# A decoder layer on one core: expert rows, gates and decay sums placed elsewhere in the trunk, and nine row slots in place of five in the second table pass

## The chip, the cores and the metric

One core of one Trainium2 chip runs the whole layer in one launch. The metric is the device time of one execution in microseconds (us). Five engines work beside each other and meet only at semaphores: PE (TensorE, matrix products), DVE (VectorE), ACT (ScalarE), POOL (GpSimd, here mainly the issuer of indirect gathers) and SP (SyncE, here only an issuer of DMAs).

## The reference

One layer over 1024 tokens of width 1024, float32.

```
h = x @ w_in                      # q,k,v,f of the forgetting attention | q,k,v of the window attention
                                  # | pool | conv (gated) | 4 x 1024 gate logits
c = cumsum(log_sigmoid(f + b_f))  # "decay sums", added to the scores of the forgetting attention
merged = sum over 4 branches of sigmoid(gate_b) * (y_b @ p_b)
x1 = LN(alpha*x + merged @ w_out)
# PEER: per token 8 heads x 16 experts out of 16384, by two top-16 lists of 128 sub-keys
act = gelu(x1 . u_tab[idx]);  out = LN(alpha*x1 + sum_e g_e*act_e * v_tab[idx_e])
```

## The kernel before

**Two ways to the experts.** The 1024 tokens are 8 chunks of 128. For chunks 0 to 4 the rows of `v` (and of `u` for chunks 0 to 3) are fetched by indirect gathers: one gather brings 128 table rows of 4 KB, one for each partition (512 KB), into one slot of `ring`, and DVE uses it once: a dot product for a `u` row (L155), a scaled addition for a `v` row (L158, L161). There are 1152 such rows (`NROW`), in one fixed order. POOL issues all gathers in that order in `gather_rows` (L126); gather n waits until row n - 5 has been used, since `ring` has `NR` = 5 slots. Chunks 5 to 7 (and the `u` side of chunk 4) go through the whole tables as matrix products: a first pass over 128 blocks of `u` (PE, L1738) and a second pass over 128 blocks of `v` (PE, L1775).

**The stages.** They run one after the other, each a block that ends when every engine, POOL's gathers included, is done: (A) `project`, `attention`, `merge` for tokens 0 to 255; `ffn_head`, which turns and scores chunks 0 and 1 and chooses the experts of chunk 0; (B) `project`, `attention`, `merge` for tokens 256 to 1023; `ffn`. In stages B, DVE uses expert rows between its other operations, by lists written out by hand: `PROJ_ROWS` (2 rows at each of 35 places), `ATT_ROWS` (3 at each step of the forgetting attention, 7 at each step of the window attention) and `MERGE_ROWS` (2 and 3 in turn for each of 32 items, then 9 at each of 6 chunks). Before `ffn` 393 rows are used, 56 more beside its scoring, the rest beside the table passes.

**`choose`** (L1354) is the choice of a chunk's experts on DVE, cut into `NT` = 136 steps. Chunk 0 is chosen at the end of `ffn_head`, where POOL then issues the first five gathers. Chunk 1 is chosen inside `project` B, 16 steps at each of the first 6 places and 4 steps at each of the next 10.

**`project`**: 30 weight blocks through PE, ACT empties the banks. DVE gates the convolution's input, sums 31 taps (L489), makes the pooling windows in between, then normalizes. The pooling products `mix_windows` (L396) for groups 0 and 1 stand after block 22, for groups 2 and 3 after block 24, where they wait for `pool_low` 0 and 1 on DVE. The products for the decay (`f_mm`) come after the last block.

**`attention`** begins with the decay: ACT takes abs, exp and log, DVE the running sum and its split into three parts (L966 to L987); the first score product (L815) waits for that. In B the 32 gate items (64 half items, 24 matmuls each) are computed on PE in the gaps of attention, one half item at each of the first 64 steps.

**`merge`** B reads items (projection strips and gates) through three buffers on SP's queue; behind the first three stand the eight `wo` blocks of 512 KB, and the fourth item's load behind those.

**`ffn`**: the place of everything that DVE does beside the rows is given by a row number: `dense_row(u)` says which row stands at block u of the passes (2.9 rows a block in the first, 2.1 in the second). `product(j)` (L1902), which PE needs for blocks 4j to 4j + 3 of the second pass, stands at `dense_row(126 + 4j)`. Its input loads wait for PE to have finished block 4j - 9. From row `VALUES_FROM` on, POOL issues a small gather (L1705) ahead of each of 128 rows. At the end stand the norms of the three dense chunks.

## Time and profile before

| | us |
|---|---|
| median of 3 runs (lowest, highest) | 3799.37 (3798.06, 3823.38) |
| the profiled execution | 3801.12 |
| its span | 3799.3 |
| mean granted TensorE clock | 0.912 |
| busy: PE, DVE, ACT, POOL | 3139.9, 2668.6, 835.2, 1625.7 |
| moved by DMA | 1071.14 MB, 282 GB/s over the span |

The span runs from the first to the last instruction; times in the rows count from its start. Busy time is a sum over stages with different limits, so it is read stage by stage.

### The profile page before, as it was taken

Reading aid. Unit: us, or ns where it says so; the run is one execution under the profiler, and the core shown is the slowest. Engines: PE = TensorE matmul, PEld = TensorE weight load, DVE = VectorE, ACT = ScalarE, POOL = GpSimd, SP = SyncE. Lnnn points to the kernel's source line nnn. Section 1 sums busy time; section 2 is a strip of 40 time slices with the busy share of each in tenths; the row PEclk is TensorE's granted clock in tenths of the full one; section 3 lists DMA queues with packets and bytes.
Section 4 is the critical chain, followed back from the end, with each engine's and each line's share of the span. In section 5 each row is a group of like instructions: output and inputs, shape, how many; then the busy total and the mean of one; then the engine's idle time right before and its main releaser. Section 6 shows DMA issues by size and latency. Waiting matters only on the chain.

```text
span 3799.3 us, 40326 instructions
## 1 busy us (share of the span) xinstructions
PE 3139.9 (83%) x14161; PEld 1731.4 (46%) x14161; DVE 2668.6 (70%) x5156; ACT 835.2 (22%) x2014; POOL 1625.7 (43%) x1321
## 2 busy tenths in 40 slices
PE   6579849855999995874699989999999998889960
PEld 5458526443667663431344444444444443334420
DVE  5655467984777654878689796887957764555677
ACT  6434211102222221210110174462810000000000
POOL 5200002241444433655435343434426567776564
PEclk9779979877999997996899999999999999999985
DMA  9369434352878746986869889989899999999996
GB/s 287 121 234 371 165 117 159 122 172 97 275 260 267 249 177 240 366 327 233 314 234 379 306 302 342 341 326 349 306 408 365 383 353 334 325 342 354 398 361 216
DMA packets 313114, 1071.14 MB, mean 282 GB/s; under 512 B 36688, under 2 KB 63056, under 8 KB 309328
## 3 DMA queue, kind: packets, MB, share of 16 engines
q0 software_dynamic: 170704, 606.75, 44.9%
q1 hardware_dynamic: 101760, 361.13, 25.7%
q10 hardware_dynamic: 40448, 100.68, 7.3%
q8 instruction: 113, 1.85, 0.2%
q14 instruction: 89, 0.73, 0.1%
HBM read 930.53 MB, written 137.89 MB: 281 GB/s over the span
## 4 chain that ended last, share of the span: by engine, by line
PE 17%; DMA 14%; POOL 11%; DVE 6%; issue 4%; ACT 1%; DVEq 0%; ACTq 0%
PE ps L1738 13%; DMA rows<-v,expert_ids 7%; POOL rows L126 7%; DMA rows<-u,expert_ids 4%; POOL hidden_sums L1705 4%; DVE rows L155 2%; DMA h_side_kept<-mixer_state 1%; DVE row_sums L161 1%; PE ps L105 1%; PE ps L106 1%; PE ps L107 1%; DMA mixer_state<-u_t 1%; PE ps L1756 1%; PE ps L1757 1%; DVE shared_64k L1902 0%
## 5 line engine op out<-in xcount | busy, mean ns | idle before, releaser
L126 POOL DMA_INDIRECT rows<-u,expert_ids x512 | 647.9, 1265 | 1231.6 <-DVE hidden_sums L155 714.1
L126 POOL DMA_INDIRECT rows<-v,expert_ids x640 | 749.0, 1170 | 771.3 <-DVE row_sums L161 604.1
L161 DVE SCALAR_TENSOR_TENSOR row_sums<-rows,hidden_sums,row_sums 128x1024 f32<-128x1024 f32 x630 | 796.7, 1282 | 352.7 <-DMA rows<-v,expert_ids 328.7
L1738 PE MATMUL ps<-turned_rows,mixer_state 128*128 128x512 f32 x2048 | 900.9, 599 | 8.1 <-DMA mixer_state<-u_t 7.3
L1775 PE MATMUL ps<-shared_64k 128*128 128x512 f32 x1536 | 678.5, 604 | 41.5 <-DVE shared_64k L1902 35.2
L1738 PEld LDWEIGHTS ps<-turned_rows,mixer_state 128*128 128x128 f32 x2048 | 388.4, 192 | 481.0 <-issue 470.3
L1775 PEld LDWEIGHTS ps<-shared_64k 128*128 128x128 f32 x1536 | 296.7, 194 | 423.3 <-issue 423.3
L155 DVE CUSTOM_DVE_ANT_0 rows<-rows,branches 128x1024 f32<-128x1024 f32 x256 | 311.0, 1219 | 100.2 <-DMA rows<-u,expert_ids 96.4
L105 PE MATMUL ps<-x_hi_t_b,shared_64k 128*128 128x384 f16 x912 | 302.6, 332 | 70.9 <-DMA shared_64k<-w_pairs_kept 52.5
L155 DVE CUSTOM_DVE_ANT_0 rows<-rows,x_first 128x1024 f32<-128x1024 f32 x256 | 304.6, 1220 | 33.7 <-DMA rows<-u,expert_ids 30.7
L106 PE MATMUL ps<-x_lo_t_b,shared_64k 128*128 128x384 f16 x912 | 302.2, 331 | 0.0
L107 PE MATMUL ps<-x_hi_t_b,shared_64k 128*128 128x384 f16 x912 | 301.8, 331 | 0.0
L1853 ACT ACTIVATE branches<-ps 128x384 f32<-128x384 f32 x128 | 62.6, 489 | 532.3 <-PE ps L1738 507.4
L1705 POOL DMA_INDIRECT hidden_sums<-h_side_kept,value_places x128 | 151.7, 1185 | 39.0 <-issue 39.0
L1824 ACT ACTIVATE branches<-branches,picks_t 128x128 f16<-128x128 f16 x384 | 152.4, 397 | 43.5 <-DVE branches L1894 43.4
L1825 ACT ACTIVATE branches<-branches,picks_t 128x128 f16<-128x128 f16 x384 | 151.7, 395 | 0.0
L105 PEld LDWEIGHTS ps<-x_hi_t_b,shared_64k 128*128 128x128 f16 x912 | 91.1, 100 | 131.6 <-DMA shared_64k<-w_pairs_kept 53.0
L1894 DVE TENSOR_TENSOR branches<-picks_t,iota_sb 128x512 f16<-128x512 f32 x192 | 122.9, 681 | 5.6 <-PE ps L1757 3.6
L107 PEld LDWEIGHTS ps<-x_hi_t_b,shared_64k 128*128 128x128 f16 x912 | 90.6, 99 | 61.8 <-issue 4.4
L106 PEld LDWEIGHTS ps<-x_lo_t_b,shared_64k 128*128 128x128 f16 x912 | 90.6, 99 | 57.2 <-issue 3.9
L489 DVE SCALAR_TENSOR_TENSOR shared_64k<-conv_in_b,dw_sb_b,shared_64k 128x768 f32<-128x768 f32 x120 | 112.8, 1010 | 0.0
L105 PE MATMUL ps<-branches,shared_64k 128*128 128x384 f16 x192 | 64.2, 335 | 55.3 <-DMA shared_64k<-s_pairs_kept 55.3
(562 smaller groups left out, 4622.5 us busy)
## 6 DMA issues: line engine op xcount, KB each, us to landing
mixer_state<-u_t ACTq DMA_DIRECT2D x128, 512.0 KB
shared_64k<-v SPq DMA_DIRECT2D x128, 512.0 KB
rows<-strips SPq DMA_DIRECT2D x32, 768.0 KB
h_kept<-branches ACTq DMA_DIRECT2D x32, 768.0 KB
shared_64k<-weights_kept SPq DMA_DIRECT2D x32, 768.0 KB
shared_64k<-h_kept SPq DMA_DIRECT2D x32, 768.0 KB
shared_64k<-s_pairs_kept SPq DMA_DIRECT2D x32, 512.0 KB
rows<-w_t SPq DMA_DIRECT2D x30, 512.0 KB
```

Of the source, the lines that this page charges most:

```text
L105: pe.matmul(out, a_hi, b_hi, start=first, stop=False)
L106: pe.matmul(out, a_hi, b_lo, start=False, stop=False)
L107: return pe.matmul(out, a_lo, b_hi, start=False, stop=last)
L126: nc.gpsimd.indirect_dma_start(ring[:, n % NR, :], None, A["u" if r < NSEL else "v"], bass.IndirectOffsetOnAxis(ap=M["idx"][:, c, e:e + 1] ...
L155: nc.vector.tensor_tensor_reduce(src, src, x1, 1.0, 0.0, ALU.mult, ALU.add, hid[:, c % 2, e:e + 1]).then_inc(used, 1)
L161: nc.vector.scalar_tensor_tensor(acc[:, e % 2, :], src, hid[:, c % 2, e:e + 1], acc[:, e % 2, :], ALU.mult, ALU.add).then_inc(used, 1)
L1705: nc.gpsimd.indirect_dma_start(M["hid"][:, HYB % 2, e:e + 1], None, A["h_side"], bass.IndirectOffsetOnAxis(ap=M["place"][:, e:e + 1], axis ...
L1738: m = pe.matmul(ps[:, 4 + u % 4, 0:UT], uk[u % 4][:, k, :], x1t[:, k, :], start=k == 0, stop=k == KD - 1)
L1775: m = pe.matmul(ps[:, 2 + 2 * d + half, :], pr[j // 4 % 3][:, d, j % 4, :], vt[j % 6][:, 512 * half:512 * half + 512], start=j == 0, stop= ...
L1824: act.activation(ah[:, n % 4, t, :], o1[:, n % 4, t, :], ACT.Copy, scale=pt[:, 3, tok])
L1825: ins = act.activation(o1[:, n % 4, t, :], o1[:, n % 4, t, :], ACT.Copy, scale=pt[:, 2, tok])
L1894: ins = nc.vector.tensor_tensor(to[:, n % 4, :, :], pt[:, f, 4 * q:4 * q + 4].rearrange("p (t o) -> p t o", o=1).to_broadcast([P, 4, NKEY] ...
```

## The change

1. **Expert choice.** `ffn_head` chooses nothing and gathers nothing; it stores the scores of both chunks. `project` B loads both and chooses both, one after the other, before anything else on DVE. POOL's gathers start there, from row 0.
2. **Decay.** In both groups its products come after block 11 of `project`, ACT's part after the emptying of block 12, DVE's part after taps 0 to 7. `attention` no longer has it.
3. **Windows.** `mix_windows` for groups 2 and 3 stand after the last block.
4. **Gates.** The first `EARLY` = 6 of 32 items are computed at the end of `project` B as six more blocks; the other 26 (52 half items) in attention, with every fourth step of the first 48 left out.
5. **Rows.** 35, 257, 64 and 28 rows in project, attention, merge's items and merge's norms, in place of 70, 193, 80 and 50. Before `ffn` that makes 384 in place of 393, and every row number in `ffn` is nine lower.
6. **Merge.** The `wo` loads are spread, one after every third item's load.
7. **Slots.** From row `LATE_FROM` = `dense_row(131)` = 821 on there are nine slots: the five of `ring` and four in `turned_rows`, the memory of the first pass's stationary operand. POOL waits for the end of that pass before the gather of row 821.

```diff
-PROJ_ROWS = spans_of(0, [2] * 35)
-PROJ_PICKS = [(16 * i, 16 * i + 16) for i in range(6)] + [(96 + 4 * i, 100 + 4 * i) for i in range(10)]
-ATT_ROWS = spans_of(PROJ_ROWS[-1][1], [0] + [3] * (N_UNIT_B + 2) + [7] * (GB.nc + 1))
-MERGE_ROWS = spans_of(ATT_ROWS[-1][1], [2, 3] * (ITEMS // 2) + [9] * GB.nc)
-FILL = 2 * ITEMS
+PROJ_ROWS = spans_of(0, [1] * 35)
+ATT_ROWS = spans_of(PROJ_ROWS[-1][1], [0] + [4] * (N_UNIT_B + 2) + [9] * (GB.nc + 1))
+MERGE_ROWS = spans_of(ATT_ROWS[-1][1], [2] * ITEMS + [5] * GB.nc)
+EARLY = 6
+FILL_STEPS = [s for s in range(N_UNIT_B + 2 + 2 * (GB.nc + 1)) if s >= N_UNIT_B or s % 4 != 3]
+FILL = 2 * (ITEMS - EARLY)
...
+def row_tile(M, n):
+    slot = ROW_SLOT[n]
+    return M["ring"][:, slot, :] if slot < NR else M["late_rows"][slot - NR]
...
-        if n >= NR:
-            pool.wait_ge(M["used"], n - NR + 1)
+        if ROW_AFTER[n] is not None:
+            pool.wait_ge(M["used"], ROW_AFTER[n] + 1)
... project: SP
-            sp.dma_start(M["sco"], A["scores"][1]).then_inc(S["scores_in"], 16)
+            for i in range(2):
+                sp.dma_start(M["sco"][i], A["scores"][i]).then_inc(S["scores_in"], 16)
...
+            def early_store(i):
+                sp.wait_ge(evac, nh * (B_ALL + i + 1))
+                sp.dma_start(A["gates"][i], spare).then_inc(early_st, 16)
+            for b in range(NP, NU):
                 sp.wait_ge(unit_done, nh * (b - NP + 1))
+                src = A["w_pairs"][b] if b < B_ALL else A["s_pairs"][b - B_ALL][:, :, 0:KD, :]
+                sp.dma_start(wp[b % NP][:], src).then_inc(w_in[b % NP], 16)
+                if b >= B_ALL + NP:
+                    early_store(b - B_ALL - NP)
... project: ACT
+        def decay_logs():
+            act.wait_ge(f_mm, 1)
+            for half, o in g.halves():
+                ins = act.activation(fz[:, o:o + g.w], ps[0:H, 4 + half, 0:g.w], ACT.Identity, ...)
+            act.activation(fts, fz, ACT.Abs).then_inc(f_abs, 1)
+            act.activation(fts, fts, ACT.Exp, scale=-1.0).then_inc(f_exp, 1)
+            act.activation(fts, fts, ACT.Ln, bias=1.0).then_inc(f_ln, 1)
...
-                if not g.first:
-                    gate_exps(act, M, S, 0)
+            if b in (5, 11) and not g.first:
+                gate_exps(act, M, S, b // 6)
+            if b == 12:
+                decay_logs()
-            if b == 25:
-                pool_high(2)
-                pool_high(3)
+        for b in range(B_ALL, NU):
+            evacuate(b)
+        pool_high(2)
+        pool_high(3)
... project: POOL
-            gather_rows(nc, pool, M, A, NR, R_PROJ + NR)
+            gather_rows(nc, pool, M, A, 0, R_PROJ + NR)
... project: PE
-            if b == 24:
-                for gr in (2, 3):
-                    pe.wait_ge(pool_lo, gr - 1)
-                    mix_windows(gr)
-        (f_lo, evac waits and the decay products)
+            if b == 11:
+                decay_sums()
+        for b in range(B_ALL, NU):
+            pe.wait_ge(w_in[b % NP], 16 * (b // NP + 1))
+            for half, o in g.halves():
+                pe.wait_ge(evac, nh * (b - depth) + half + 1)
+                unit(b, half, o)
+        for gr in (2, 3):
+            pe.wait_ge(pool_lo, gr - 1)
+            mix_windows(gr)
... project: DVE (decay() holds the operations taken out of attention)
+            for i in range(2):
+                choose(nc, dve, M, S, M["sco"][i], i, i, 0, NT)
         taps(0, 8)
+        decay()
         dve.wait_ge(evac, nh * 12)
... attention
-        return range(min(step, FILL), min(step + 1, FILL))
+        return [FILL_STEPS.index(step)] if step in FILL_STEPS else []
-        pe.wait_ge(f_c, 1)
... merge: SP
-            for k in range(KD):
-                sp.dma_start(wo[k], A["wo_pairs"][k]).then_inc(wo_in, 16)
             for i in range(NPAIR, ITEMS):
                 sp.wait_ge(product, nh * (i - NPAIR + 1))
                 item_load(i)
+                if i % 3 == 0 and i // 3 <= KD:
+                    sp.dma_start(wo[i // 3 - 1], A["wo_pairs"][i // 3 - 1]).then_inc(wo_in, 16)
... ffn_head
-        sp.wait_ge(s_out, 8)
-        sp.dma_start(A["scores"][1], sco[1]).then_inc(kept, 16)
-        sp.wait_ge(kept, 16)
-        gather_rows(nc, pool, M, A, 0, NR)
+        for i in range(NA):
+            sp.wait_ge(s_out, 4 * i + 4)
+            sp.dma_start(A["scores"][i], sco[i]).then_inc(kept, 16)
+        sp.wait_ge(kept, 16 * NA)
-        gate_exps(act, M, S, 0)
-        choose(nc, dve, M, S, sco[0], 0, 0, 0, NT)
... ffn
+LATE_FROM = dense_row(NBLK + 3)
+ROW_SLOT = [n % NR for n in range(LATE_FROM)]
+ROW_AFTER = [n - NR if n >= NR else None for n in range(LATE_FROM)]
+for _n in range(LATE_FROM, NROW):
+    _m = (_n - LATE_FROM) % (NR + LATE)
+    ROW_SLOT.append(NR + _m if _m < LATE else (LATE_FROM + _m - LATE) % NR)
+    ROW_AFTER.append(next((k for k in range(_n - 1, -1, -1) if ROW_SLOT[k] == ROW_SLOT[_n]), None))
...
+            if n == LATE_FROM:
+                pool.wait_ge(h_mm, NBLK)
             gather_rows(nc, pool, M, A, n, n + 1)
...
+        rows_of = M["x1t"].rearrange("p k t -> p (k t)")
+        M["late_rows"] = [rows_of[:, D * i:D * i + D] for i in range(LATE)]
```

## Rows read from the trace of the kernel before

**Rows 1.** Windows of the stages: engines' busy time and counts, granted clock, DMA, GB/s

```profile
core 0: us, PE busy (x) PEld busy (x) DVE busy (x) ACT busy (x) POOL busy (x), PEclk, DMA share, GB/s
553.60:696.90 143.30, 143.26 (x864) 85.35 (x864) 114.21 (x306) 22.02 (x42) 32.04 (x23) 0.98 0.47 154
621.00:826.00 205.00, 145.30 (x895) 87.62 (x894) 200.62 (x307) 22.32 (x44) 54.53 (x34) 0.84 0.41 128
881.00:930.80 49.80, 7.15 (x17) 3.78 (x17) 35.68 (x47) 20.08 (x22) 13.59 (x10) 0.59 0.38 127
930.00:1316.00 386.00, 381.64 (x2440) 264.68 (x2440) 272.29 (x476) 85.81 (x207) 177.06 (x148) 0.99 0.78 259
1316.00:1482.00 166.00, 142.25 (x784) 93.62 (x784) 88.50 (x116) 39.45 (x134) 49.57 (x44) 0.86 0.48 171
1482.00:1674.00 192.00, 132.05 (x768) 74.19 (x768) 152.16 (x256) 35.98 (x42) 117.09 (x80) 0.90 0.95 356
1720.00:1815.00 95.00, 38.64 (x144) 15.57 (x144) 79.41 (x150) 0.31 (x1) 46.01 (x37) 0.68 0.64 215
1972.00:2954.00 982.00, 940.18 (x2825) 436.09 (x2825) 790.91 (x1847) 375.57 (x1147) 425.28 (x379) 0.98 0.93 343
2954.00:3674.00 720.00, 678.53 (x1537) 296.70 (x1536) 440.89 (x553) 3.84 (x6) 494.61 (x409) 0.97 0.96 357
```

**Rows 2.** Windows of the end of the second pass and what follows

```profile
3560.00:3644.00 84.00, 84.00 (x197) 37.12 (x197) 54.18 (x42) 0.00 (x0) 48.94 (x37) 1.00 1.03 405
3674.00:3764.00 90.00, 0.13 (x1) 0.00 (x0) 69.10 (x55) 0.00 (x0) 57.95 (x50) 0.53 0.91 323
```

**Rows 3.** Windows of DVE on the row slots: busy, rows used, clock, DMA share, GB/s

```profile
930.00:1316.00 386.00, 177.26 (x148) 0.99 0.78 259
3461.00:3674.00 213.00, 120.01 (x96) 0.98 1.00 383
3674.00:3764.00 90.00, 68.99 (x54) 0.53 0.91 323
```

**Rows 4.** POOL in 3085 to 3461: busy and count, then its waits for DVE

```profile
3085.00:3461.00 376.00, 297.96 (x257) 0.96 0.93 335
...
POOL rows L126 <- DVE row_sums L161: 0.9, 3, 0.3
```

**Rows 5.** The page's group of the v rows on DVE: busy, mean ns

```profile
L161 DVE SCALAR_TENSOR_TENSOR row_sums<-rows,hidden_sums,row_sums 128x1024 f32<-128x1024 f32 x630 | 796.7, 1282 | 352.7 <-DMA rows<-v,expert_ids 328.7
```

**Rows 6.** Timeline from chunk 0's choice to project B, then SP's wait for the store

```profile
481.11 1.07 DVE L1368 MAX8 best_keys_a<-scores_in_a 128x8 f32<-128x128 f32 x5 [19.74 <-ACT scores_in_a L1534]
...
501.75 0.33 SPq L1510 DMA_DIRECT2D scores_kept<-branches  x1
...
528.67 0.29 DVE L1483 TENSOR_TENSOR gates<-exponents_a,gate_sum_a 128x128 f32<-128x128 f32 x1
...
541.35 0.93 SPq L259 DMA_DIRECT2D branches<-x_t  x2
...
SPq L2162 <- DMA scores_kept<-branches: 3.9, 1, 3.9
```

**Rows 7.** Timeline: PE's long idle times in the bracket; start of the decay on ACT

```profile
172.32 0.29 PE L815 MATMUL ps<-mixer_state 128*128 128x128 bf16 x1 [15.13 <-DVE mixer_state L987]
...
816.37 2.29 PE L396 MATMUL ps<-branches,pool_w_sb_b 128*128 128x384 f32 x3 [42.06 <-DVE branches L533]
...
917.70 0.84 ACT L708 ACTIVATE shared_64k<-row_sums 8x768 f32<-8x768 f32 x1 [8.24 <-PEq L1989]
...
930.77 0.50 PE L815 MATMUL ps<-mixer_state 128*128 128x384 bf16 x1 [40.67 <-DVE mixer_state L987]
...
1521.99 0.50 PE L105 MATMUL ps<-branches,shared_64k 128*128 128x384 f16 x1 [13.96 <-DMA shared_64k<-s_pairs_kept]
```

**Rows 8.** Windows of the taps (L489) in project A, POOL at work and not

```profile
90.00:107.00 17.00, 17.00 (x22) 0.95 0.97 282
121.00:138.00 17.00, 17.00 (x44) 0.80 0.01 2
```

More of the change, by code:

```diff
@@ L151, in use_rows @@
             dve.drain()
[L152 to L153 removed]
+        src = row_tile(M, n)
+        dve.wait_ge(M["landed"][ROW_SLOT[n]], 16 * ROW_TURN[n])
         if r < NSEL:
@@ L245, in project @@
     S = {"exp_in": sem("exp_in"), "exp_out": sem("exp_out"), "sc_free": sem("sc_free"),
-         "scores_in": sem("scores_in"), "scores_at": lambda o: 16}
+         "scores_in": sem("scores_in"), "scores_at": lambda o: 32}
+    f_in, f_abs, f_exp, f_ln, f_z = (sem(n) for n in "f_in f_abs f_exp f_ln f_sig".split())
+    early_st = sem("early_gates_stored")
+    fts, spare, c72 = M["acc"][0:H, 0, 0:n], M["spare"], M["c72"]
+    NEARLY = 0 if g.first else EARLY
+    NU = B_ALL + NEARLY
     block = ctx.enter_context(nc.Block())
@@ L297, in evacuate @@
                 act.wait_ge(unit_done, nh * b + half + 1)
-                act.activation(dst[b][:, o:o + g.w], ps[:, bank(b, half), 0:g.w], ACT.Copy, scale=RWS
-                               ).then_inc(evac, 1)
+                if b > B_ALL:
+                    act.wait_ge(early_st, 16 * (b - B_ALL))
+                act.activation((dst[b] if b < B_ALL else spare)[:, o:o + g.w], ps[:, bank(b, half), 0:g.w], ACT.Copy,
+                               scale=RWS).then_inc(evac, 1)
         def pool_high(gr):
@@ L397, in mix_windows, with decay_sums @@
             m.then_inc(pool_mm, 1)
+        def decay_sums():
+            pe.wait_ge(f_lo, 1)
+            for half, o in g.halves():
+                tok = slice(o, o + g.w)
+                for k in range(KD):
+                    m = mm3(pe, ps[0:H, 4 + half, 0:g.w], M["fwh"][:, k, :], M["fwl"][:, k, :], xh[:, k, tok],
+                            xl[:, k, tok], k == 0, k == KD - 1)
+            m.then_inc(f_mm, 1)
         for b in range(B_ALL):
@@ L437, in _, with decay @@
         steps = iter(() if g.first else PROJ_ROWS)
-        picks = iter(() if g.first else PROJ_PICKS)
         def rows():
-            for a, b in [next(picks, (0, 0))]:
-                if a < b:
-                    choose(nc, dve, M, S, M["sco"], 1, 0, a, b)
             for a, b in [next(steps, (0, 0))]:
                 use_rows(nc, dve, M, a, b)
+        def decay():
+            negc, mid = pa[0:H, 16:16 + n], spare[0:H].bitcast(BF16)[:, 0:n]
+            ones, tok = spare[0:H, 0:n], slice(t0, t0 + n)
+            dve.wait_ge(f_ln, 1)
+            nc.vector.scalar_tensor_tensor(fz, fz, 0.0, fts, ALU.min, ALU.subtract).then_inc(f_z, 1)
+            nc.vector.memset(ones, 1.0).then_inc(f_z, 1)
+            dve.wait_ge(f_z, 2)
+            nc.vector.tensor_tensor_scan(fts, ones, fz, 0.0, ALU.mult, ALU.add).then_inc(f_z, 1)
+            dve.wait_ge(f_z, 3)
+            if g.first:
+                nc.vector.tensor_copy(M["clast"][0:H], fts[:, n - 1:n])
+                nc.vector.tensor_scalar(negc, fts, -1.0 / SC, None, ALU.mult)
+            else:
+                nc.vector.tensor_scalar(negc, fts, M["clast"][0:H], -1.0 / SC, ALU.add, ALU.mult)
+            dve.drain()
+            nc.vector.tensor_copy(c72[0:H, tok], negc)
+            dve.drain()
+            nc.vector.tensor_tensor(fts, negc, c72[0:H, tok], ALU.subtract)
+            dve.drain()
+            nc.vector.tensor_copy(mid, fts)
+            dve.drain()
+            nc.vector.tensor_copy(c72[32:32 + H, tok], mid)
+            nc.vector.tensor_tensor(c72[64:64 + H, tok], fts, mid, ALU.subtract)
+            dve.drain()
         nc.vector.memset(M["mean_w"][:], 1.0 / 512)
@@ L625, in attention @@
             groups.append(("sy", n - 1))
-    f_abs, f_exp, f_ln, f_z, f_c = (sem(n) for n in "f_abs f_exp f_ln f_sig f_cum".split())
     s_done, s_read, p_done = sem("scores"), sem("scores_read"), sem("probs")
@@ L1157, in _ @@
             sp.dma_start(M["ln"][:], A["ln"][:, 0:2]).then_inc(ln_in, 16)
-            for k in range(KD):
-                sp.dma_start(wo[k], A["wo_pairs"][k]).then_inc(wo_in, 16)
             for i in range(NPAIR, ITEMS):
@@ L2004, in mixer @@
         M["fz"] = M["acc"][0:H, 1, 0:n]
+        M["spare"] = s1("spare_", [P, n], F32)[:]
         conv_consts(nc, c1, M, A, g.first)
@@ L2023, in mixer @@
         M["pt"] = [turned[:, 0:8, :], turned[:, 8:16, :]]
-        M["ft"], M["ones_t"], M["negc"] = (probs[0:H, i, 0:n] for i in range(3))
         M["sp"] = probs[:, 0:2, :].rearrange("p a (h k) -> p (a h) k", h=4)
@@ L2120, in build_mix @@
     mixa = M["mixa"] = keep("mixer_state", [P, 4608], F32)
-    M["landed"] = [sem(f"landed{i}") for i in range(NR)]
+    M["landed"] = [sem(f"landed{i}") for i in range(NR + LATE)]
     M["stage_sems"] = {}
```

100 lines of the change are left out of this document (33 added, 67 removed).

## The prediction

> **What bounds the kernel now.** I read the chain of waits first: it ends on gathered v rows and their use on DVE, with the norms of the dense chunks behind. Then I read the windows stage by stage, since each stage ends for a reason of its own.
>
> The second table pass ends at 3674, but rows go on to 3764 [rows 1, 2]: PE is idle for 90 us, DVE uses 54 rows at 1.67 us each [rows 3], though one use takes 1.28 us [rows 5]. The ring of five is too short there: the DMA engines move 323 GB/s, against 405 GB/s just before [rows 2]. Inside the pass the DMA share is 0.96 [rows 1]. From 3085 to 3461 POOL issues 257 gathers in 376 us, 1.46 us each, and waits 0.9 us for DVE [rows 4]; there POOL is the limit and slots are not. The first pass is PE's: 940 of 982 us busy [rows 1].
>
> Ahead of the passes no one engine rules. The forgetting attention is PE's (382 of 386 us), the window attention nobody's (PE 142, DVE 88 of 166), merge's items DMA's (share 0.95, 356 GB/s), merge's norms DVE's (79 of 95 us) [rows 1]. Project B is DVE's: 201 of 205 us busy in the middle, while PE waits 42 us for the windows [rows 1, 7]. Between the last score's store at 501.75 and project B at 541.35 only DVE's choice and POOL's five gathers are left to do [rows 6].
>
> **The change part by part**, against the profiled execution: span 3799.3, time 3801.1, the median of the runs 1.7 us lower.
>
> *Head.* The choice of chunk 0 (481.11 to 528.96, 47.9 us, 27 us of it behind the last score store) and the five gathers leave the stage. What is late next is the store itself: 501.75 + 0.33 + 3.9 = 506.0 [rows 6]. Project B starts 35 us earlier. If the gap of a stage's end, 541.35 - 528.96 = 12.4 us with the gathers in it, kept half its length without them, it would be 29 us. The first of the two score stores is issued 20 us earlier and hidden. Sum: **-35**.
>
> *Decay.* In B the first score product comes 13.1 us after the decay's first operation, at 917.70 [rows 7]; all that goes. In A PE waits 15.1 us, part of it for the convolution's end; I take half, 7.5 us, with 0 and 13.1 as bounds. In `project` the decay now stands on DVE after tap 7: some 8 us in B (13.1 at most, table loads on ACT being in that), half of it in A. In A it lies beside PE's wait for the weight blocks; that the windows of groups 2 and 3 no longer stop PE at block 24 pays for it. A's sum: **-7.5**.
>
> Here a row speaks against moving A's blocks forward: while POOL splits weights, DVE manages 22 taps in 17 us, 0.77 us each, and 44 taps in 17 us when it has finished [rows 8]. The three splits left at that point were met by DVE in either order, so I add nothing. The Trainium skill, "SBUF — State Buffer", section "SBUF: two separate sides", calls the pair of ports that DVE and GpSimd share an exclusive lock, held for a whole instruction also by a DVE operation with two SBUF inputs against a GpSimd one that reads SBUF. The trace agrees (0.77 against 0.39 us). By this rule the same number of splits blocks the same time wherever they fall, which is again zero.
>
> *Project B*, from its start (0 = 541.35 before). PE: the first block at +12; 18 blocks in 143.3 us are 7.96 us each [rows 1]; 30 blocks and 6 early gate items make 287 us, the decay's 48 matmuls 8 us (143.3/864 = 0.166 each), the last windows 3 us: +310. ACT and DVE parts on these and the mean's products I put at 10 us (an estimate; 0 to 20): +320. DVE: two choices of 47.9 us from about +20, six rows (7.7 us): +124. The section that took 205 us loses 18 of its 36 rows (23 us) and the rest of chunk 1's choice (40 of 136 steps, among them the dearest: 24 us taken, 14 by share), and gains the decay (8 us): 166 us, so +290. DVE is done 20 us before PE: the windows' wait of 42 us is filled with gate items, and PE is late next. From the mean's end to the first score took 49.8 us [rows 1]; without the decay (13.1) and four of ten rows (5.1) it is 31.6. The first score stands at +352, before at 930.77 - 541.35 = +389. Sum: **-37.5**. What depends on cover: ACT's wait for the two exponents lies at blocks 5 and 11, at about +60 and +108, when the choices have reached them (about +50 and +98); the conv gate at block 16 (+148 with the decay) needs DVE at +128. Were the choices 20 us slower, block 16 would stall PE by as much as they exceed that. The early gates' single buffer adds a wait: the emptying of one item waits for the store of the one before, 384 KB in a period of 7.96 us; queued behind it is the next item, and half a period is spare. On POOL nothing stands ahead of the gathers but the split of the small decay weights; row 0 is needed at +117, and asked for at about +68.
>
> *Attention B.* PE loses 12 of the 50 half items of the first part, 24 matmuls each, 48 us: floor 338. DVE gains 49 rows (148 before [rows 3]) at 1.28 us, 63 us: busy 272 + 63 = 335. Both engines would have to be full and wait for each other nowhere; the two floors are alike, so I put 26 us on top: 364, -22 (bounds -48 and +15). The bytes are no limit yet: 259 GB/s [rows 1] with a third more rows is about 330. The window part gains 15 rows, 19 us of DVE in a stage where nobody is full: +13 (0 to +25, at 1.67 us a row). Sum: **-9**.
>
> *Merge.* 16 rows fewer among the items are 8.4 MB, at 356 GB/s 24 us; the wait for the fourth item behind the `wo` blocks, 13.96 us [rows 7], goes, but its bytes are still moved: half. **-30** (-14 to -38). In the norms 22 rows fewer, 28 us of DVE in a stage that is DVE's: **-26**; PE's 39 of 95 us are no limit.
>
> *First pass*: nothing but nine lower row numbers: 0.
>
> *Second pass.* 331 rows instead of 322, by PE's block numbers in the same places. Up to the value gathers (134 us before) rows are limited by DMA and DVE; nine slots give perhaps -6 (0 to -20), less a wait at row 821 for the end of the first pass: DVE has rows 817 to 820 still in the ring, some 5 us of cover, and the gathers behind it on POOL wait too. The stretch with two gathers a row stays as it is: POOL. After it, before: 96 rows beside PE in 213 us and 54 alone in 90 us [rows 3]. Now 159 rows: PE needs 211 us for its 41 blocks (197 matmuls in 84 us, 12 a block, are 5.1 us a block [rows 2]); at 400 instead of 383 GB/s 3.6 MB more go to rows, 103 of them; 56 are left, at 1.45 us (between DVE's 1.28 and today's 1.67) 81 us. 292 instead of 303. Sum with the first part: **-17**. `product` keeps DVE within 9 blocks of PE, so rows cannot run away from the pass: behind the last product (row 1071) 81 rows are always left.
>
> Total: -7.5 - 35 - 37.5 - 9 - 30 - 26 - 17 = -162. 3801.1 - 162 = 3639, by the median 3638 us.
>
> **The rivals.**
>
> *Nine slots bring nothing* (0.15). For it: share 0.96 over the whole pass, and POOL the limit in half of it. Against it: 323 GB/s in the last 90 us [rows 2]. Then nine rows more cost 15 us at 1.67, instead of -17: 3670. A page has a rule on this side: the Trainium skill, "HBM Reference", section "Specifications (TRN2)", gives an effective 358 GB/s per core. The pass's mean of 357 fits it, the 405 of 3560 to 3644 does not; this core may have its pair's share too, for all that the rows show.
>
> *DVE takes attention over* (0.10). For it: DVE already waits for PE in each step, so four rows may stand in series with the score chain. Then 63 + 25 us come on top, +88 instead of -9: 3735. Against it: PE was the full engine, and loses 48 us.
>
> *The ring was the brake all through the pass* (0.10). If rows go at DVE's rate wherever POOL allows and PE's 41.5 us of non-busy time shrinks, the 810 us become 760: 3605.
>
> *Slower* (0.03). In the second pass rows and PE's stream share the DMA engines; nine outstanding gathers of 4 KB pieces could lower their total rate. The pass moves 0.357 x 720 + 0.323 x 90 = 286 MB, with nine rows 291. At 290 GB/s it would take 1003 us, +193: 3848. It decides below 291 MB / 955 us = 305 GB/s, at which the other 145 us are eaten. The lowest rate in the rows of that stretch today is 323.
>
> *Parts that don't do what they say*: the head's gap staying (+6), block 16 stalling (+20) are within the range.
>
> **How the numbers follow.** Forecast 0.60, the rivals as above, 0.02 left. Single terms can be off by 20 to 30 us, several of them in either direction; 3590 to 3705 takes in the forecast's bounds, "nothing from nine slots" and "brake all through" and leaves out "DVE takes over" and the slow end. About 1% is what a measurement here can tell from no change. Faster by over 1% (below 3761): 0.93; within 1%: 0.04; slower: 0.03.
>
> **What would show it.** Project B's first instruction near 506 less what A gives (498), no choice in the head. First score of attention B about 352 us later, with PE's 42 us wait gone and a wait for DVE or ACT of some 10 us before the mean's products; wrong if PE stalls at block 16. Forgetting attention near 364 us with DVE above 0.9 busy; wrong if PE's share drops below 0.85. Merge's items near 162 us, no wait of 14 us in it. `ffn` starts some 145 us earlier; the first pass unchanged at 982 us. After the second pass rows alone at 1.45 us or less, about 80 us; wrong if it is still 1.67 or if the pass itself grows beyond 730 us.

## The result

The kernel after took 3709.3 us (median of 10 runs, 3699.9 to 3766.1), the kernel before 3808.9 beside it (3798.1 to 3850.6). The ratio is 0.975, 95% interval 0.970 to 0.980: faster, by 100 us by these medians and by 96 between the profiled executions, where 162 were forecast, and 4 us above the top of the range. The profiled execution took 3705.3 us, its span 3703.4. An execution over 1.5% above the fastest of its kernel is left out of the ratios here and below: one of the ten (3766.1), two of e10's four and e7's profiled one.

**Stage by stage.** First PE instructions of each stage, from the timeline; each number is the difference of two such times:

| stage | before | after | change | forecast |
|---|---|---|---|---|
| attention A's first score, from the start | 172.3 | 164.1 | -8 | -7.5 |
| from there to the first product of project B | 381.3 | 348.2 | -33 | -35 |
| project B, to the first score | 377.2 | 331.5 | -46 | -37.5 |
| forgetting attention | 389.0 | 446.5 | **+57.5** | **-22** |
| window attention, to the first item product | 174.8 | 188.6 | +14 | +13 |
| merge items | 179.6 | 159.1 | -20.5 | -30 |
| merge norms | 149.5 | 112.9 | -36.6 | -26 |
| chunk scoring | 148.7 | 150.1 | +1.4 | 0 |
| first pass, to the first product of the second | 982.5 | 978.1 | -4 | 0 |
| from there to the last row used | 808.8 | 788.7 | -20 | -17 |

One row of this table holds the miss: 80 us in the forgetting attention. The others together are 13 us better than forecast.

The windows of the kernel after that answer to [rows 1, 2], columns as there:

```profile
core 0: us, PE busy (x) PEld busy (x) DVE busy (x) ACT busy (x) POOL busy (x), PEclk, DMA share, GB/s
512.30:655.60 143.30, 143.27 (x872) 85.11 (x873) 132.99 (x527) 30.83 (x54) 18.59 (x15) 0.99 0.38 129
655.00:831.00 176.00, 166.65 (x1438) 115.07 (x1435) 155.07 (x197) 29.70 (x55) 34.91 (x26) 0.99 0.44 137
843.80:1290.30 446.50, 386.98 (x2153) 257.05 (x2153) 329.92 (x561) 86.09 (x211) 237.66 (x197) 0.86 0.80 274
1290.30:1479.00 188.70, 144.04 (x785) 94.39 (x786) 106.11 (x160) 36.05 (x117) 71.22 (x60) 0.82 0.57 200
1479.00:1638.00 159.00, 134.74 (x768) 75.84 (x768) 133.36 (x224) 35.82 (x42) 75.14 (x64) 0.94 0.98 366
1638.00:1751.00 113.00, 68.13 (x289) 29.25 (x290) 77.01 (x158) 0.42 (x2) 38.88 (x29) 0.80 0.59 205
1901.00:2873.00 972.00, 937.83 (x2824) 435.79 (x2825) 785.44 (x1825) 375.27 (x1146) 411.28 (x375) 0.98 0.93 344
2879.00:3592.40 713.40, 679.30 (x1536) 297.78 (x1536) 450.63 (x572) 1.90 (x3) 498.87 (x420) 0.97 0.97 368
3592.40:3668.00 75.60, 0.23 (x1) 0.00 (x0) 70.91 (x57) 0.00 (x0) 49.07 (x49) 0.53 0.97 388
```

Read the third row against the forgetting attention in [rows 1]. PE has 288 matmuls fewer, 48 us of work, and is busy for 387 us where it was busy for 382: the granted clock fell from 0.99 to 0.86, and 60 us of the stage are PE's idle time where 7 were (389.0 less 381.6 between the same borders). DVE did what was asked (330 us busy, 335 forecast) at a busy share of 0.74, not above 0.9. In the last row rows alone move 388 GB/s where [rows 2] had 323.

Where the head, project B and the first item changed hands (timeline; in brackets the engine's idle time ahead and what ended it), against [rows 6, 7]:

```profile
148.46 3.75 PE L477 MATMUL ps<-conv_acc_a,mean_w_a 128*128 128x256 f32 x8 [16.61 <-DVE branches L606]
...
495.27 0.33 SPq L1550 DMA_DIRECT2D scores_kept<-branches  x1
499.99 0.93 SPq L271 DMA_DIRECT2D branches<-x_t  x2
...
512.33 0.50 PE L107 MATMUL ps<-x_hi_t_b,shared_64k 128*128 128x384 f16 x1 [17.72 <-DMA shared_64k<-w_pairs_kept]
...
843.79 0.48 PE L881 MATMUL ps<-mixer_state 128*128 128x384 bf16 x1 [17.40 <-PEq L2032]
...
1478.93 0.50 PE L107 MATMUL ps<-branches,shared_64k 128*128 128x384 f16 x1 [28.98 <-DMA shared_64k<-s_pairs_kept]
```

Project B's loads follow the last score store by 4.7 us, with no choice between. PE's wait ahead of the first score is 17.4 us, before 40.7. The wait of 14.0 us at the fourth item [rows 7] has gone: behind the first item PE waits 18 us for the items' loads, 4.1 at most, where it waited 36. The 29.0 us are the wait at the first item, which was there before (first item, kernel before):

```profile
1494.59 0.50 PE L105 MATMUL ps<-branches,shared_64k 128*128 128x384 f16 x1 [22.15 <-DMA shared_64k<-s_pairs_kept]
```

The 7 us by which it grew stand in the window attention's +14.

**What the forgetting attention waits for** (columns: engine, line, releaser, us in total, times, longest; the first fence is DVE's, the second PE's):

```profile
DVE shared_64k L1040 <- PE ps L898: 43.1, 16, 6.2
DVE rows L162 <- DMA rows<-u,expert_ids: 21.4, 14, 4.4
DVE branches L1068 <- PE ps L921: 20.1, 20, 2.7
DVE row_sums L168 <- DMA rows<-v,expert_ids: 11.5, 9, 3.1
```

```profile
PE ps L901 <- DVE shared_64k L1040: 39.8, 12, 6.5
```

PE waits 12 times for DVE's copy of turned scores, and DVE 16 times for PE's turn of them. Each waits for the other, in different steps. By their places in the timeline eight of PE's twelve waits stand in steps without a half item (22.7 us of the 39.8). Four stand in steps that have one (17.2 us, at 896.5, 999.1, 1102.1 and 1205.9), and such waits stay when no step is left out: 18.6 us in e2 below, 18.0 in e3. The recorded expectations of e8 and e12 put all twelve into the emptied steps. The first of the four:

```profile
896.51 0.45 PE L901 MATMUL ps<-ident,branches 128*128 128x128 f32 x1 [4.54 <-DVE shared_64k L1040]
```

Two steps of the stage (timeline, PE, DVE and ACT):

```profile
908.46 1.22 DVE L162 CUSTOM_DVE_ANT_0 rows<-rows,x_first 128x1024 f32<-128x1024 f32 x1
...
909.06 1.24 PE L884 MATMUL ps<-shared_64k,branches 64*128 64x256 f32 x4
...
911.35 1.06 PE L921 MATMUL ps<-shared_64k 128*128 128x64 f32 x8
...
914.04 0.69 DVE L1040 COPY shared_64k<-ps 128x512 f32<-128x512 f32 x1
...
914.88 0.45 PE L901 MATMUL ps<-ident,branches 128*128 128x128 f32 x1 [2.47 <-DVE shared_64k L1040]
...
917.02 2.33 PE L884 MATMUL ps<-shared_64k,branches 64*128 64x256 f32 x4
...
919.37 0.53 PE L107 MATMUL ps<-x_hi_t_b,shared_64k 128*128 128x384 f16 x1
...
920.42 1.23 DVE L162 CUSTOM_DVE_ANT_0 rows<-rows,x_first 128x1024 f32<-128x1024 f32 x1 [0.80 <-DMA rows<-u,expert_ids]
...
922.38 0.33 PE L107 MATMUL ps<-x_hi_t_b,shared_64k 128*128 128x384 f16 x1
...
924.33 0.93 PE L898 MATMUL ps<-ident,shared_64k 128*128 128x128 f32 x7
...
924.97 0.69 DVE L1040 COPY shared_64k<-ps 128x512 f32<-128x512 f32 x1 [2.30 <-PE ps L898]
```

The first step has no half item. PE is through at 912.4 and waits 2.5 us for DVE, which has four rows to do before its next copy. Behind that gap PE works at the lower of its two clock levels: the score products at 917.02 take 2.33 us (1.24 at 909.06, same shape), a half item's matmul 0.53 us, and 0.33 from 921.6 on. That step then takes PE 10 us, and now DVE, done with its rows, waits for the turn. Over the stage 15 of 38 half items took 5.1 to 6.9 us instead of 4.1, nine of them the first behind a step without one; before, it was one of 50. The Trainium skill, "TensorE: Matmul & The Clock Gate", section "A second HAM failure mode: psum-queue depth-cycling", tells of short idle times between groups of matmuls that make the clock go back and forth between its levels. The trace agrees, with 0.86 granted over the stage.

### The profile page after: what moved, and what is told of

Read it like the earlier page. It is cut to its first block, busy times and chain, and to the rows that moved or that the text cites. A ratio compares the mean times of both kernels' runs of the same rounds, so it can differ in the third digit from the quotient of the medians.

```text
span 3703.4 us, 40330 instructions
## 1 busy us (share of the span) xinstructions
PE 3186.3 (86%) x14161; PEld 1751.6 (47%) x14161; DVE 2672.3 (72%) x5156; ACT 835.8 (23%) x2013; POOL 1565.2 (42%) x1321
## 4 chain that ended last, share of the span: by engine, by line
PE 18%; DMA 14%; POOL 11%; DVE 5%; issue 4%; ACT 1%; DVEq 0%; ACTq 0%; POOLq 0%
PE ps L1781 13%; DMA rows<-v,expert_ids 8%; POOL rows L133 5%; DMA rows<-u,expert_ids 4%; POOL hidden_sums L1746 4%; POOL turned_rows L133 3%; DMA mixer_state<-u_t 1%; DVE rows L162 1%; DVE row_sums L168 1%; PE ps L107 1%; PE ps L108 1%; PE ps L109 1%; DMA h_side_kept<-mixer_state 1%; PE ps L1799 1%; DMA turned_rows<-v,expert_ids 1%
## 5 line engine op out<-in xcount | busy, mean ns | idle before, releaser
L133 POOL DMA_INDIRECT rows<-u,expert_ids x477 | 581.3, 1219 | 841.4 <-DVE hidden_sums L162 714.4
L133 POOL DMA_INDIRECT rows<-v,expert_ids x527 | 593.2, 1126 | 686.0 <-DVE row_sums L168 527.8
L168 DVE SCALAR_TENSOR_TENSOR row_sums<-rows,hidden_sums,row_sums 128x1024 f32<-128x1024 f32 x518 | 654.4, 1282 | 254.7 <-DMA rows<-v,expert_ids 233.4
L107 PE MATMUL ps<-x_hi_t_b,shared_64k 128*128 128x384 f16 x912 | 313.8, 344 | 18.5 <-DMA shared_64k<-w_pairs_kept 17.7
L162 DVE CUSTOM_DVE_ANT_0 rows<-rows,branches 128x1024 f32<-128x1024 f32 x221 | 268.7, 1219 | 69.8 <-DMA rows<-u,expert_ids 67.2
L108 PE MATMUL ps<-x_lo_t_b,shared_64k 128*128 128x384 f16 x912 | 312.4, 343 | 0.0
L109 PE MATMUL ps<-x_hi_t_b,shared_64k 128*128 128x384 f16 x912 | 311.3, 341 | 0.0
L168 DVE SCALAR_TENSOR_TENSOR row_sums<-turned_rows,hidden_sums,row_sums 128x1024 f32<-128x1024 f32 x112 | 143.4, 1285 | 80.2 <-DMA turned_rows<-v,expert_ids 68.6
L133 POOL DMA_INDIRECT turned_rows<-v,expert_ids x113 | 131.9, 1167 | 50.5 <-issue 31.1
```

What stands on the lines that cost most here:

```text
L107: pe.matmul(out, a_hi, b_hi, start=first, stop=False)
L108: pe.matmul(out, a_hi, b_lo, start=False, stop=False)
L109: return pe.matmul(out, a_lo, b_hi, start=False, stop=last)
L133: nc.gpsimd.indirect_dma_start(row_tile(M, n), None, A["u" if r < NSEL else "v"], bass.IndirectOffsetOnAxis(ap=M["idx"][:, c, e:e + 1], ax ...
L162: nc.vector.tensor_tensor_reduce(src, src, x1, 1.0, 0.0, ALU.mult, ALU.add, hid[:, c % 2, e:e + 1]).then_inc(used, 1)
L168: nc.vector.scalar_tensor_tensor(acc[:, e % 2, :], src, hid[:, c % 2, e:e + 1], acc[:, e % 2, :], ALU.mult, ALU.add).then_inc(used, 1)
```

## The experiments

All are small edits of the kernel after, with its times beside the kernel before (3807 to 3817 us). "Stage" is the forgetting attention, from its first score to the first window transposition; "rows" are the gathers issued in it. For e10 no ratio was formed.

| kernel | rows, half items | stage us | clock | DVE busy | DVE waits for rows | median us | ratio (95%) |
|---|---|---|---|---|---|---|---|
| before | 148, 50 | 389.0 | 0.98 | 272 | 2 | 3808.9 | |
| after | 197, 38 | 446.5 | 0.86 | 330 | 33 | 3709.3 | 0.975 (0.970-0.980) |
| e1 three rows | 150, 38 | 380.3 | 0.93 | 272 | 7 | 3742.3 | 0.983 (0.977-0.990) |
| e2 half items each step | 197, 50 | 428.8 | 0.95 | 330 | 43 | 3706.7 | 0.972 (0.965-0.980) |
| e3 no early gates | 197, 50 | 432.7 | 0.94 | 331 | 40 | 3692.8 | 0.969 (0.962-0.976) |
| e4 five slots | 197, 38 | 439.6 | 0.87 | 330 | 33 | 3753.6 | 0.984 (0.978-0.989) |
| e5 half width on DVE | 197, 38 | 391.4 | 0.92 | 229 | 76 | 3661.4 | 0.965 (0.958-0.972) |
| e6 half bytes | 197, 38 | 423.7 | 0.88 | 327 | 13 | 3699.7 | 0.972 (0.966-0.977) |
| e7 three rows, no early gates | 150, 50 | 390.2 | 0.98 | 273 | 3 | 3735.9 | 0.980 (0.974-0.986) |
| e8 useless matmuls | 197, 38+12 | 436.3 | 0.93 | 330 | 42 | 3704.2 | 0.973 (0.969-0.978) |
| e9 copies on ACT | 197, 38 | 447.9 | 0.85 | 300 | 29 | 3744.5 | 0.983 (0.978-0.988) |
| e10 e3 with e9 | 197, 50 | 436.5 | 0.94 | 302 | 41 | 3725.4 | |
| e11 half width, half bytes | 197, 38 | 370.3 | 0.95 | 225 | 18 | 3657.9 | 0.962 (0.955-0.968) |
| e12 5,5,5,1 rows | 195, 38 | 459.9 | 0.85 | 329 | 31 | 3754.4 | 0.985 (0.977-0.993) |
| e13 the 1 elsewhere | 200, 38 | 471.7 | 0.82 | 335 | 45 | 3774.0 | 0.989 (0.986-0.993) |
| e14 after again | 197, 38 | 446.9 | 0.86 | 330 | 37 | 3717.0 | 0.977 (0.974-0.980) |
| e15 e3 again | 197, 50 | 430.3 | 0.93 | 330 | 44 | 3690.4 | 0.969 (0.966-0.971) |

The same stage took 446.5, 439.6 and 446.9 us in three profiles (after, e4, e14) and 432.7 and 430.3 in two (e3, e15), so a difference of 7 us between two profiles says nothing. e5, e6 and e11 leave out or replace half of each of the 200 rows, and their results are not the layer's.

**Rows and half items, crossed (e1, e2, e3, e7).** The edits:

```
e1  [4] * (N_UNIT_B + 2) + [9] * ..  ->  [3] * .. + [7] * ..      MERGE_ROWS [2] * ITEMS -> [4] * ITEMS
e2  FILL_STEPS = list(range(2 * (ITEMS - EARLY)))
e3  EARLY = 0; FILL_STEPS = list(range(2 * ITEMS)); its stores and their wait removed
e7  e3 and [3] * .. + [15] * ..      MERGE_ROWS [5] * GB.nc -> [6] * GB.nc
```

> The changed kernel with three rows a step in the forgetting attention and seven in the window attention, as before the change; the 64 rows go to merge's items (four an item). The forgetting attention took 389 us before and 446 in the changed kernel, with 12 half items of gates less. If rows stand in series with the score chain (theory 'rows in series'), it falls by 49 x 1.28 = 63 us or more, to 360 to 385, and PE's granted clock does not matter. If the gaps that the missing gate items leave bring the clock down and that makes the chain slow (theory 'clock'), gaps stay, the clock stays below 0.95 and the stage stays above 400. Whole kernel: merge's items grow by about 64 x 1.3 = 80 us, so no gain in all.

> The changed kernel with a half item of gates at each of the first 52 steps, none left out; four rows stay. Theory 'rows in series': PE gets 12 half items more in the forgetting attention, 48 us of work, the stage stays at 446 or grows. Theory 'clock': PE has no gaps of a whole half item, the granted clock goes back above 0.95 and the stage shortens to 410 to 430 in spite of more work; the window attention, with 2 half items in place of 14, shortens by 10 to 30 us.

> The changed kernel with no gate items in project B: all 64 half items in attention, one at each step as before the change, and four rows a step. Theory 'rows in series': 389 + 63 = 452 us in the forgetting attention, clock or no clock. Theory 'clock': clock above 0.95 and 390 to 425 us. Project B loses 6 blocks, but DVE is only 20 us ahead of PE there by my sum, so it shortens by 20 us.

> No early gates and a half item at each step (as in the run without early gates, 3692.8), and besides three rows in place of four in each step of the forgetting attention, fifteen in place of nine in each step of the window attention and six in place of five beside each chunk of the norms. With three rows the forgetting attention took 380 us at 38 half items; with 50 of them I expect 390 to 400 against 432.7 in the run without early gates. The window attention (VectorE 106 of 194 us, DMA share 0.58) should take 195 to 215, the norms stay within 5 us. Theory 'a row costs its VectorE time only where VectorE stands in the chain': sum 20 to 35 us below 3693. Rival 'a row costs 1.3 to 1.5 us wherever it is put': no gain, 3685 to 3700.

The stage's windows of e1, e2, e3 and e7, in this order:

```profile
851.00:1231.20 380.20, 358.21 (x2152) 245.46 (x2152) 271.64 (x513) 85.22 (x211) 179.79 (x150) 0.93 0.77 256
```

```profile
844.90:1273.70 428.80, 394.32 (x2441) 269.09 (x2441) 330.38 (x561) 92.57 (x223) 239.93 (x197) 0.95 0.86 297
```

```profile
833.50:1266.20 432.70, 398.08 (x2441) 270.71 (x2441) 330.68 (x561) 92.85 (x223) 236.08 (x197) 0.94 0.84 295
```

```profile
829.00:1219.20 390.20, 383.17 (x2441) 265.86 (x2441) 272.93 (x514) 90.86 (x223) 179.15 (x150) 0.98 0.79 264
```

Taken one by one, e1 came out as 'rows in series' had it (380.3, though with the clock at 0.93), e2 as 'clock' had it (428.8; its window attention, 184.9 us for 188.6, hardly shortened), and e3 lies between its two ranges (432.7).

Four kernels make a square. With three rows a step, taking half items away gives 10 us (390.2 to 380.3). With four rows it costs 14 to 18 (432.7 and 428.8 to 446.5), or 7 to 11 if e4's 439.6 is taken for the kernel after. The fourth row costs 39 to 43 us where half items stand in every step, 0.8 to 0.9 us a row, and 59 to 66 us, 1.3 to 1.4 a row, where they don't: there more than the 1.2 us for which DVE works on it. Of the 56 us between e7 and the kernel after, 30 are the two edits taken singly (+40 and -10) and 26 belong to the pair (19 by e4's profile). e7 is the kernel before once more in this stage, and takes its time (390.2 against 389.0).

The rest of e7's expectation fell. 41 of the rows moved out of the stage went to the window attention. It and the items took 429.6 us against 351.1 in e3, 78 us more, 1.9 us each; only the 6 in the norms were cheap (119.1 us against 112.3, 1.1 each). A DMA share of 0.58 in the window attention was no room: the rows came fifteen at a time, DVE waited 47 us for them there (28 in e3), and PE 52 us for DVE (15 in e3). The mean share, 0.62 in e7, is made of stretches without rows (0.00 from 1219.2 to 1246.0 us) and stretches full of them (0.91 and 320 GB/s from 1249 to 1269, 0.95 and 334 from 1289 to 1309). Whether the transfers or the ring of five slots holds the rows back in the full stretches, no run separates. (Its profiled execution was 46 us longer than its median, so the 78 us are uncertain; without that execution e7's median is 3724.6, 32 us above e3's, where the stages of the two profiles add up to 43.) In e1, 51 rows more in these two stages cost 80 us, 1.6 each.

**What of a row costs (e5, e6, e11).**

```
e5   use_rows: src[:, 0:w], x1[:, 0:w], acc[:, .., 0:w], w = 512 for R_PROJ <= n < R_PROJ + 200
e6   gather_rows: the same rows from a table of 512 columns into row[:, 0:512]
e11  both
```

> The kernel after, but the 200 rows taken between the first score and the window attention are worked on over 512 of their 1024 columns on the VectorE (the other half is left out of the result); their transfers stay whole. The forgetting attention took 446.5 us, VectorE 330 of it, with 33 us of VectorE waiting for rows still on their way. Theory 'rows in series': the rows' 4.6 us stand in each step between VectorE's copy of one turned score group and the next, so halving them takes about 100 us from VectorE and the stage falls to TensorE's own chain, 340 to 375 us, the kernel to about 3620 to 3640. Rival 'the rows' transfers': four rows of 512 KB and the gate strip set the step, VectorE only waits longer for them, and the stage stays above 425 us, the kernel above 3685. Rival 'clock alone': the steps without gate matmuls still leave a gap, the granted clock stays near 0.86 and the stage at 415 or more.

> The kernel after, but each of the same 200 rows brings 256 KB in place of 512 KB (rows of another place of the table, so the result is not the reference's); VectorE works on full width as before. Theory 'rows in series': only the 33 us of waiting for rows can go, part of it comes back as waits for TensorE, and the stage falls from 446.5 to 420 to 440 us, the kernel by 10 to 25 us. Rival 'the rows' transfers': the stage falls below 400 us.

> The kernel after with both halvings for the 200 rows of the forgetting attention: 256 KB each, and 512 columns on VectorE (a different result). Halving VectorE's part gave 391.4 us with 75 us of waiting for rows, halving the bytes 423.7 us. Theory 'two limits in a row, VectorE and then the transfers, over TensorE's own chain': with both halved the stage falls to the 355 to 372 us that the prediction took from TensorE's work, granted clock 0.95 or more, kernel 3625 to 3645. Rival 'the steps without gate matmuls alone': their gaps and the lower clock stay, the stage ends at 380 or more.

Windows of e5, then its two largest waits for rows; e6; e11:

```profile
844.80:1236.20 391.40, 358.01 (x2153) 245.79 (x2153) 229.03 (x561) 86.19 (x211) 196.93 (x197) 0.92 0.87 312
```

```profile
DVE rows L163 <- DMA rows<-u,expert_ids: 38.3, 34, 4.4
DVE row_sums L169 <- DMA rows<-v,expert_ids: 37.2, 34, 4.9
```

```profile
845.20:1268.90 423.70, 375.58 (x2153) 252.81 (x2153) 327.36 (x561) 86.20 (x211) 242.93 (x197) 0.88 0.56 168
```

```profile
849.90:1220.10 370.20, 345.97 (x2128) 241.39 (x2152) 225.41 (x560) 85.88 (x211) 203.57 (x197) 0.95 0.65 192
```

DVE's part of the rows is worth 55 us, the bytes 23 (in e6, as expected), both together 76. In e5 the stage stopped at 391, above my 340 to 375, because the transfers took over: DVE's waits for rows grew from 33 to 76 us. With both halved 370.3 us remain, within what I expected. I read them as TensorE's own chain with the gaps that are still in it (346 busy, 24 idle, 9 of these waits for DVE's copy). That is near the 364 I had forecast for four whole rows. The whole kernels stayed above what I expected, e5 by 21 us and e11 by 13.

**The clock alone (e8).** In the 12 empty steps:

```
+ pe.wait_ge(g_out, ...); for k in range(KD): mm3(pe, gate_bank, xh[..P], xl[..P], xh[..g.w], xl[..g.w], ..)
```

> The kernel after, and in the 12 steps of the forgetting attention that have no half item TensorE runs 24 matmuls of 128x384 whose result nobody reads (nothing else changes; 12 x 4.1 = 49 us more work at the full clock). Theory 'clock': the gap in these steps (39.8 us of TensorE waiting for VectorE's copy) lets the granted clock fall to 0.86 and the next step takes 10 to 12 us in place of 7.5; with the gap filled the granted clock is 0.94 or more and the stage falls from 446.5 to 425 to 435 us although more is computed, the kernel by 10 to 20 us. Rival 'load alone': the added work lies in the gap at best, the stage stays at 446 or grows by up to 15 us.

```profile
854.70:1291.00 436.30, 400.32 (x2440) 271.92 (x2440) 330.43 (x561) 87.22 (x211) 236.68 (x197) 0.93 0.81 280
```

The stage fell by 10 us with 49 us more matmul work in it, 1 us outside what I expected (by 3 us if e4's 439.6 is taken for the kernel after); the whole kernel's time does not tell it from the kernel after. PE's waits for DVE's copy fell from 39.8 to 20.1 us, and the clock rose from 0.86 to 0.93. So leaving the steps empty saved nothing: filled with work for nobody, the stage does not grow. But the gap in them isn't the larger part of the miss.

**Another place for load (e9, e10, e12, e13).** `a == 0` copies for the later chunks moved from DVE to ACT (e9; e10 on e3); in e12 and e13 `[1 if u % 4 == 2 else 5 ..]` and `[1 if u % 4 == 0 else 5 ..]` in place of `[4] * ..`.

> The kernel after, but in the later chunks' attention the first copy of each step's turned scores (0.69 us, 48 times, on VectorE) is made by ScalarE, which already makes the second. VectorE loses about 30 of its 330 us in the forgetting attention, ScalarE (86 us busy) gains about 25. Theory 'rows in series on VectorE': halving the rows took 101 us of VectorE and 55 us of the stage, so 30 us take 12 to 20 us: 446.5 falls to 425 to 435, the kernel by 10 to 20 us. Rival 'the copy now waits in ScalarE's queue': there it stands behind the next exponential, which waits for VectorE's read of the scores after four rows, so TensorE gets its turned scores 2 us later each step and the stage grows by up to 50 us.

> The run without early gates (stage 432.7 us, kernel 3692.8) with the copies of the run before this one moved to ScalarE. With a half item in each step a row cost 0.85 us of the stage; 30 us less of VectorE should give 15 to 25 us: stage 408 to 418, kernel 3670 to 3680. Rival as before: slower, above 3700.

> The kernel after with the same rows in other proportions: in the forgetting attention 5, 5, 5 and 1 rows in place of 4, 4, 4 and 4, the single row in the step before the one without a half item (there TensorE, with no gate matmuls ahead of its next copy, waited for VectorE in 12 places, 39.8 us). Theory 'in series': between two copies VectorE needs 1.14 us a row and about 2 us for its own work, TensorE 7.5 us with a half item and 3.4 us without. With 5 rows beside a half item both need about 7.6 us, with 1 row in the empty step both about 3.4 us; four steps take 26 to 29 us in place of 34 to 37, if the rows arrive (16 rows and 3 half strips need about 28 us at the 360 GB/s that the merge items reach). Stage 446.5 to 375 to 410 us, kernel 3650 to 3680. Rival 'rows cost by their number': nothing changes, 440 us or more.

> As the run before this one, with the single row two steps away from there, so that five rows stand in the step in which TensorE has no half item. Theory 'in series': TensorE then waits for VectorE 1 us longer in each of the 12 places and the single row's step is short for VectorE where TensorE has 7.5 us of work: stage 450 to 475 us, kernel 3710 to 3735. Rival 'rows cost by their number': the same as the run before this one within 5 us.

The first three fell, e12 by 50 us. e13's stage came within its range, its time (3774.0 us) did not. e9 took 30 us from DVE and the stage nothing (447.9): in place of PE's 39.8 us for DVE's copy, which had been 12 waits, stands this, the copy now being in ACT's queue behind the next exponential:

```profile
PE ps L901 <- ACT shared_64k L790: 45.7, 11, 7.0
```

A load taken from an engine helps only if the step's chain gets shorter with it. e12 and e13 keep the matmuls and nearly the rows (195 and 200 in the stage, for 197). Both are slower than four, four, four, four, by 13 us and more. But neither tests what it was made for. One of the emptied steps in e12:

```profile
908.93 1.22 DVE L162 CUSTOM_DVE_ANT_0 rows<-rows,x_first 128x1024 f32<-128x1024 f32 x1
...
913.51 1.22 DVE L162 CUSTOM_DVE_ANT_0 rows<-rows,x_first 128x1024 f32<-128x1024 f32 x1
...
915.66 0.69 DVE L1040 COPY shared_64k<-ps 128x512 f32<-128x512 f32 x1
...
916.50 0.44 PE L901 MATMUL ps<-ident,branches 128*128 128x128 f32 x1 [3.62 <-DVE shared_64k L1040]
```

Five rows, all there in time, stand between DVE's copy before and the one that PE waits for. So it is in each wait of PE for this copy, in e12 and in e13: five rows ahead of it, never the single one, which falls ahead of a neighbouring step's copy. The edit that puts it there, `u % 4 == 3`, was not run. So e12's waits for the copy grew to 55.6 us from 39.8, and the forecast of 375 to 410 us for a well placed single row is neither confirmed nor refuted. DVE's waits for rows don't explain it: 31 us in e12 where the kernel after has 33. The 12 us between e12 and e13 lie in the direction expected, but 4 to 7 of them may be the five rows more (0.8 to 1.4 us each).

Of the 51 us by which e12's profiled span is longer than that of the kernel after, 25 arose ahead of the first pass; its second pass took 745 us for work that took 713 (755 in e13, 765 in e8, 732 in e2, 712 in e14). Where the pass is long DVE waits in it for the loaded inputs of `product` (79 us in e12, 97 in e13, 120 in e8, 72 in e2), for which it doesn't wait at all in the kernel after and in e14. What makes them late is open.

**Nine slots (e4)**, `ROW_SLOT.append(_n % NR)`:

> The changed kernel with five slots to the end, all else as it is. If nine slots are worth what I forecast (17 us less with nine rows more, so 17 + 15 = 32 us against five slots), the kernel is 32 us slower than the changed one, with 1.67 us a row after the second pass. If they bring nothing, the same within 5 us.

```profile
3642.00:3740.00 98.00, 0.00 (x0) 0.00 (x0) 72.88 (x58) 0.00 (x0) 67.27 (x54) 0.50 0.90 315
```

Five slots cost 44 us by the medians and 34 by the ratios, each of which has its own runs of the kernel before beside it; the forecast had 32 between the two (-17 against +15). In the profiles the way from the second pass's start to the last row is 789 us with nine and 847 with five (with nine 780 to 826 in the other runs, e7's aside). Rows alone take 76 us in place of 101 and move 388 GB/s in place of the 315 of the line above. The pass itself, 713 against 747, lies within the 712 to 765 that nine slots show by themselves.

**The size of it, once more (e14, e15).**

> The kernel after, unchanged, once more beside the next run: 3690 to 3720 us, forgetting attention 440 to 450 us (446.5 in its first profile, 439.6 in the run with five slots, which does the same work there).

> The run without early gates and with a half item in each step, once more: if a gap in TensorE's work costs what the stages showed, it stays 10 to 20 us below the run before this one (stage 425 to 435 against 440 to 450, the later chunks' projections 382 against 398, the window attention some 5 us longer); if its first time was chance, the two agree within 5 us.

3717.0 against 3690.4 us in one set of rounds, with intervals that don't touch: the change without its early gate items, and a half item in each step, beats both kernels. In e15 project B takes 314.5 us to the first score where e14 has 335.2, the stage 430.3 where it has 446.9; part comes back behind them. The 27 us are more than the 10 to 20 expected.

## Why the prediction missed

*Failed step: attention B.* "Both engines would have to be full and wait for each other nowhere; the two floors are alike, so I put 26 us on top: 364". It took 446.5. The waits were named, but sized by feeling, although the prediction also held the rule for the other case, its rival "DVE takes attention over": +88 for attention B. Measured were +71. I gave it 0.10 because "PE was the full engine, and loses 48 us". That was the error: a loss on PE is a gain only in steps where PE comes last, and in eight of the 12 emptied steps DVE came last, with 22.7 us of waits. By the square, 40 us of the +57.5 are the fourth row and some 16 the emptied steps (7 to 18, by which profiles are compared). The -48 that were to be had from these are -10 even with three rows. PE's 338 us, too, hold at the full clock alone: with 0.86 granted it was busy for 387 us. The prediction also took 259 GB/s and "about 330" as no limit; the stage moved at most 312 in any of these kernels, and by e6 some 20 us hang on the bytes. The 4 us by which the time lies above the range make the miss look small: this one step is 80 us off, and the other stages gave 13 us back.

*Merge items* -20.5 for -30: the stage's bytes fell from 66.3 to 58.2 MB at 369 and 366 GB/s, which is all of the 20.5 us; the half of the 14 us wait that was counted besides gave nothing. *Merge norms* -37 for -26: 22 rows fewer took 1.7 us each off the stage, not DVE's 1.28; no run was made for the reason. That the two sum up right within 1 us is luck. *Project B* -46 for -37.5: the wait for the windows is gone (PE 167 us busy of 655 to 831), and DVE had slack (155 of 176 us). *First pass* -4 for 0, which is scatter: the unchanged kernel took 987 us there once more (e14), and 980 to 989 in the other runs. *Head* and *decay* came as forecast: attention A's first score at 164.1 us where 164.8 was expected (161.5 to 166.9 in 14 of the 16 profiles with the change, 172.0 and 176.4 in two), project B's first product at 512.3 where 511.1 was, with the store as the next thing late. *Second pass*: -20 for -17, tail 75.6 us for 81 (56 rows at 1.35 us). The rival that nine slots bring nothing is refuted by e4. The Trainium skill's 358 GB/s per core ("HBM Reference", section "Specifications (TRN2)"), which spoke for it, is the share with both cores of a pair at work; the same section has about 425 for a core alone. The trace agrees with the second, as it goes above the share: 368 over the pass, 388 in rows alone. That *DVE would be above 0.9 busy* in the stage was given as the test of the step; it is 0.74.

## What to carry on

Where two engines hand over to each other in every step, the larger of their two sums is only the floor; each step costs at least the longer of the two chains. That adding up the longer one step by step gives the time is not shown here; e12, made for it, didn't put the single row where the sum had it. Taking work from the busy engine in some steps and giving work to the other in all of them makes the other one late in those steps, here in eight of twelve. What a moved item costs is 0.8 to 1.9 us here for one and the same row, and the cheapest of the places tried was the even one: as much of everything in each step.

## What the hardware showed

The granted clock is part of the price of a gap: a wait of 2.5 us was followed by 7 us at the lower of the two levels, in which score products took 2.33 us for 1.24. Twelve half items fewer, 48 us of work at the full clock, took 11 us off PE's busy time (398 us in e3, 387 in the kernel after), and twelve useless ones made the stage 3 to 11 us shorter (436.3 against 439.6 to 446.9). A mean DMA share well below 1 is no promise of room for a burst: at 0.62 over e7's window attention DVE, using fifteen rows at a time out of five slots, waited 47 us for them, with the share at 0.9 while they came.
